# Splitting float32 weight tiles on GpSimd in four pieces, in a hybrid encoder step on one core

### Which function is being tuned?

```python
def _token_mixer(xn, lp, layer, past):
    b, t, _ = xn.shape
    proj = xn @ lp['w_in']             # (640 tokens in all, 1024) @ (1024, 7168), float32
    ...
    q = proj[..., :o1].reshape(b, t, N_HEADS, 2, QK_HEAD_DIM)
    k = proj[..., o1:o2].reshape(b, t, N_HEADS, 2, QK_HEAD_DIM)
    v = proj[..., o2:o3].reshape(b, t, N_HEADS, V_HEAD_DIM)
    xr = proj[..., o3:o4]
    gr = proj[..., o4:o5]
```

### Which lines change?

Each tile of 128 partitions x 1024 elements is split in four pieces of 256 elements a partition: high of the first quarter, low of the first quarter, high of the second, and so on. Each low piece waits for its own high piece. `split` is counted once for each tile as before, by the last low piece; the other three count in a new semaphore that nothing waits for. The two instructions of a tile become eight.

```diff
--- before.py
+++ after.py
@@ -140,7 +140,8 @@
         wl = sbe("wl", [P, KT, 5, P], F32R)
         zcol = sbe("zcol", [P, 1])
         raw_in = [sem(f"raw_in{i}") for i in range(2)]
-        highs, split, zcol_set = sem("highs"), sem("split"), sem("zcol_set")
+        highs, lows, split, zcol_set = sem("highs"), sem("lows"), sem("split"), sem("zcol_set")
+        PIECES = 4
         Q, K, V, XR, GR = range(5)
 
         ORDER = ((K, 0), (V, 0), (Q, 0), (XR, 0), (GR, 0), (K, 1), (V, 1), (Q, 1))
@@ -170,11 +171,13 @@
 
             r = raw[n_static % 2]
             pool.wait_ge(raw_in[n_static % 2], c * 16)
-            nc.gpsimd.tensor_tensor(wh[:, :, j, :], r[:, :, :], zcol[:, 0:1].rearrange("p (a b) -> p a b", a=1)
-                                    .to_broadcast([P, KT, P]), ALU.add).then_inc(highs, 1)
-            pool.wait_ge(highs, n + 1)
-            nc.gpsimd.tensor_tensor(wl[:, :, j, :], r[:, :, :], wh[:, :, j, :].bitcast(F32), ALU.subtract) \
-                .then_inc(split, 1)
+            for x in range(PIECES):
+                k = slice(x * KT // PIECES, (x + 1) * KT // PIECES)
+                nc.gpsimd.tensor_tensor(wh[:, k, j, :], r[:, k, :], zcol[:, 0:1].rearrange("p (a b) -> p a b", a=1)
+                                        .to_broadcast([P, KT // PIECES, P]), ALU.add).then_inc(highs, 1)
+                pool.wait_ge(highs, n * PIECES + (x + 1))
+                ins = nc.gpsimd.tensor_tensor(wl[:, k, j, :], r[:, k, :], wh[:, k, j, :].bitcast(F32), ALU.subtract)
+                ins.then_inc(*((split, 1) if x == PIECES - 1 else (lows, 1)))
 
         st1 = ExitStack()
         xt = sb("xt", [P, TT, D], ctx=st1)
```

### Where does the old version spend its time?

One profiled execution on the slowest core, in us unless ns is written; L12 is line 12 of the kernel. 1 busy time (PEld: TensorE's weight loads), 2 busy tenths in 40 slices (PEclk: granted clock), 3 DMA queues, 4 the chain that ended last, 5 costly groups with the idle time before them and its releaser, 6 DMA issues. The chain is left out here.

```text
span 1261.9 us, 19507 instructions
## 1 busy us (share of the span) xinstructions
PE 1093.6 (87%) x6868; PEld 787.2 (62%) x6869; DVE 540.8 (43%) x1013; ACT 268.1 (21%) x585; POOL 365.5 (29%) x221
## 2 busy tenths in 40 slices
PE   1799999899989997799989999994899999999660
PEld 1687878788877886599989996443233333333220
DVE  5425888587858875750042121116111111111016
ACT  2122433334242424521120000211000000000002
POOL 3452442516150610175664661000101110110003
PEclk9999999899989998799999999995899999999995
DMA  5361242516242420142253224925599675289976
GB/s 164 85 186 55 68 127 56 148 35 168 55 123 63 115 77 1 34 150 76 74 171 121 67 71 169 348 119 217 176 375 397 230 277 209 51 298 398 396 278 250
DMA packets 186255, 204.24 MB, mean 162 GB/s; under 512 B 13447, under 2 KB 132231, under 8 KB 186198
## 3 DMA queue, kind: packets, MB, share of 16 engines
q1 hardware_dynamic: 176582, 178.27, 42.5%
q0 software_dynamic: 3760, 12.85, 2.9%
q10 hardware_dynamic: 5856, 12.32, 2.9%
HBM read 180.27 MB, written 22.95 MB: 161 GB/s over the span
## 5 line engine op out<-in xcount | busy, mean ns | idle before, releaser
L173 POOL TENSOR_TENSOR wh<-raw,zcol 128x1024 fp32r<-128x1024 f32 x40 | 80.0, 1999 | 275.2 <-DMA raw<-in_w_in 194.7
L1703 PE MATMUL bank<-w,xe 128*64 128x512 f32 x576 | 134.0, 609 | 13.0 <-DMA w<-in_w 10.3
L597 PE MATMUL bank<-xh,wh 128*128 128x320 f32 x384 | 122.6, 319 | 0.0
L598 PE MATMUL bank<-xl,wh 128*128 128x320 f32 x384 | 119.3, 311 | 0.0
L599 PE MATMUL bank<-xh,wl 128*128 128x320 f32 x384 | 119.3, 311 | 0.0
L176 POOL TENSOR_TENSOR wl<-raw,wh 128x1024 fp32r<-128x1024 f32 x40 | 97.7, 2443 | 3.1
L1703 PEld LDWEIGHTS bank<-w,xe 128*64 128x64 f32 x576 | 40.3, 139 | 90.9 <-issue 77.0
L597 PE MATMUL bank<-wh,xh 128*128 128x256 f32 x320 | 93.5, 292 | 0.0
L598 PE MATMUL bank<-wl,xh 128*128 128x256 f32 x320 | 89.8, 280 | 0.0
L599 PE MATMUL bank<-wh,xl 128*128 128x256 f32 x320 | 89.6, 280 | 0.0
L1674 POOL TENSOR_TENSOR gate<-gate 128x1 f32<-128x1 f32 x27 | 5.2, 193 | 285.7 <-DVE idx L1780 283.3
(11 more groups left out here) (267 smaller groups left out, 2143.0 us busy)
## 6 DMA issues: line engine op xcount, KB each, us to landing
w<-in_w SPq DMA_DIRECT2D x44, 1024.0 KB, 15.6
w<-in_w SPq DMA_DIRECT2D x11, 2048.0 KB, 17.3
raw<-in_w_in SPq DMA_DIRECT2D x40, 512.0 KB, 4.5
late<-in_w SPq DMA_DIRECT2D x10, 1024.0 KB
on<-in_w SPq DMA_DIRECT2D x5, 2048.0 KB, 16.5
kc<-in_cache_k SPq DMA_DIRECT2D x8, 1024.0 KB, 6.8
vc<-in_cache_v SPq DMA_DIRECT2D x8, 1024.0 KB, 5.9
wraw<-in_w_in SPq DMA_DIRECT2D x16, 512.0 KB, 3.7
```

Source lines behind the costliest of these rows:

```text
L173: nc.gpsimd.tensor_tensor(wh[:, :, j, :], r[:, :, :], zcol[:, 0:1].rearrange("p (a b) -> p a b", a=1) .to_broadcast([P, KT, P]), ALU.add). ...
L597: nc.tensor.matmul(out, ah, bh, start=(k == 0), stop=False)
L598: nc.tensor.matmul(out, ah, bl, start=False, stop=False)
L1703: mm = nc.tensor.matmul(UPB[j * SLOT:(j + 1) * SLOT, :], xe[:, c, half * SLOT:(half + 1) * SLOT], up_rows(buf, k, k + 1)[:, 0, :, j * HF:( ...
```

### How fast was the old version?

| | before |
|---|---|
| median of 3 runs | 1267.44 us (1263.31 to 1267.51) |
| profiled execution, its own time | 1263.91 us |
| its span | 1261.9 us |
| TensorE (PE) busy | 1093.6 us, 87% |
| VectorE (DVE) busy | 540.8 us, 43% |
| GpSimd (POOL) busy | 365.5 us, 29% |
| the 40 high parts, L173 | 80.0 us, 1999 ns each |
| the 40 low parts, L176 | 97.7 us, 2443 ns each |
| high parts, shortest and longest | 1889 and 2575 ns |
| low parts, shortest and longest | 2350 and 2825 ns |
| first and last start of a high part | 19.4 and 463.6 us |

### What did the forecast say?

TensorE was taken to bound the stage, waiting mostly for VectorE, which GpSimd delays. 4 us from the first block and 7 us from the heads made about 11 us: 1267.4 - 11.4 = 1256 us, range 1247 to 1267.

### What happened to the run time?

The kernel now needs 1.0% less time.

The changed kernel takes 1252.36 us (median of 4 runs, 1250.71 to 1255.59), the kernel before 1266.22 us in the same measurement. That is 13.9 us less by the medians; the ratio is 0.9897 (95% interval 0.9869 to 0.9925). A second measurement gave 0.9890 (0.9873 to 0.9907).

What follows compares the result with a forecast made beforehand.

Steps and rivals of the forecast that it cites:

- 4 us for the first block: Setup: five VectorE operations go from 11.31 us to about 6, so the stage after starts 4 us earlier.
- 7 us for the heads: Heads: a quarter of TensorE's 30.2 us of waits, mostly for VectorE ahead of the attention-weight transposes, is saved.
- The estimate of 5 us of delay in each head: Heads: each loses some 5 us of VectorE time to waits behind running GpSimd instructions.
- The 1 to 2 us that VectorE was to give back to GpSimd: Setup: GpSimd ends near 39 us instead of 34.1, so later VectorE operations meet it and lose 1 to 2 us.
- the six added instructions: Each tile: six more GpSimd instructions cost at most 1.2 us, taking a tile from 4.3 to about 5.4 us.
- The feared case: Heads: tiles grow over 1.5 us, TensorE waits for the value tile about 2 us in seven heads; 1275 us, slower 0.08.
- the way to an even time: TensorE's waits only move elsewhere, giving an even 1264 us; chance of within half a per cent 0.22.

Runs made afterwards that it cites:

- run 53: Not a run label: in the kernel before, TensorE had run 53 matmuls in the 8 us where the changed kernel ran 41.

### Why was the prediction right, and where its terms were off?

The time came out at 1252.4 us for a forecast of 1256 within 1247 to 1267, and 13.9 us less than before for a forecast of 11.4. The direction and the mechanism held. The two terms of the sum, 4 us for the first block and 7 us for the heads, came out otherwise in the traces.

**The main cause.** Some VectorE operations that meet a running GpSimd instruction wait until it ends, so cutting GpSimd's instructions cuts VectorE's delays, and the softmax chain reaches TensorE sooner. High and low parts of 1.9 and 2.4 us became pieces of 0.61 and 0.74 us (medians); the combination of 512 attention weights fell from 2409 to 1079 ns on average and VectorE's busy time from 540.8 to 491.7 us. TensorE then waited for it 15 times and 21.0 us instead of 21 times and 30.2 us. The heads' stage runs from the first transposes of the keys to the transposes of the attention output. With pieces in the heads alone it took 444.9 us, with pieces only in the first block (where three tiles are split while VectorE normalizes the tokens) 456.3 us, with all tiles whole 458.8 us and with all in pieces 445.3 us. So the heads' stage carries most of the gain. The times agree in kind: pieces in the heads alone gave a ratio of 0.9931 (0.9914 to 0.9947), pieces in the first block alone 0.9983 (0.9969 to 0.9997).

**It is the length of the instruction, not the bytes and not the order.** With each part written in two pieces, and the same bytes, the combination took 1440 ns, between 2409 ns with whole tiles and 1079 ns with four pieces. All high pieces first and then all low ones did as well in time as the pieces in turn: ratio 0.9882 (0.9865 to 0.9898) beside 0.9890 (0.9873 to 0.9907). The Trainium skill, "SBUF — State Buffer", section "Who interferes with whom", says that VectorE and GpSimd share a pair of ports, which one of them holds for a whole instruction while the other is fully blocked. By the same section of the Trainium skill a VectorE instruction needs the pair in its two-port modes, or when it has two inputs in SBUF while the GpSimd instruction reads SBUF; one with a single input outside those modes does not contend. The trace agrees: a VectorE operation on one element, with two inputs in SBUF, took 0.53 us and ended with the GpSimd piece that it had met, while the reciprocal of 640 elements, with one input, took 4153 ns before and after.

**Step: the heads give 7 us, a quarter of TensorE's waits.** Right in kind, and too small by the traces: the stage gave 13.5 us, or 11.0 us if the other trace with whole tiles in the heads (456.3 us) is the measure. Timed, pieces in the heads alone gave 8.7 us (6.7 to 10.9), which is near the forecast; why this is less than the traces show is open. The estimate of 5 us of delay in each head was near (VectorE's busy time fell by 43.2 us over the heads' stage, 5.4 us a head), and so was the share that reaches TensorE's waits: 9.2 us, mainly the first wait of a head (1.0 to 1.2 us each, six times, and 1.9 us in the first head). What was missing is TensorE's own busy time: 5.1 us less for the same matmuls, at a mean granted clock of 0.98 instead of 0.96. Over all runs this stage's busy time was 410.0 and 407.4 us with whole tiles and 404.0 to 406.4 us wherever GpSimd's instructions were shorter. In one place the runs show the link. In the first head TensorE waited 3.08 and 3.09 us for the combination in the two kernels with whole tiles there, its granted clock then fell to 0.50 (1.2 GHz), and its next 31 matmuls took 6.00 us. With pieces it waited 0.93 to 2.81 us, the clock stayed at 1.00, and the same 31 took 4.45 us. That is 1.55 of the 5.1 us. That the rest follows from shorter waits too is not shown.

**Step: the first block gives 4 us.** This failed in its path, and by the traces in its size. VectorE's five operations that normalize the tokens did go from 11.31 to 5.06 us (6 forecast), and VectorE was done at 38.7 us instead of 45.1. The 1 to 2 us that VectorE was to give back to GpSimd did not come: from the end of the five operations to its last it took 13.1 us, and 13.2 us before. But GpSimd, which the prediction had done at 39, needed until 42.7 us: most of its pieces took 1.05 to 1.24 us each while VectorE worked beside it, not 0.61 to 0.73. The prediction priced only the six added instructions, and named this turn-taking only on its way to slower. The end of the block passed from VectorE to GpSimd, and the next stage started 2.3 us earlier, not 4. Then TensorE, after its idle wait, ran 41 matmuls in 8 us where it had run 53 before, and only 0.9 us was left at the first transposes of the keys. The timed ratios allow more: pieces in the first block alone gave 0.9983 (0.9969 to 0.9997), about 2 us, and leaving just that block whole cost 0.003 to 0.004, some 4 to 5 us, where the traces show 1 to 2 us. Its exact worth, and whether 4 us was too much, is left open.

**Why the sum still came near.** Forecast: 4 + 7 = 11 us (11.4 us was taken off, 0.4 us more than the terms give). By the traces: 0.9 + 13.5 = 14.4 us; timed: 13.9 and 14.6 us. By the traces too much for the first block and too little for the heads partly cancelled, and that is luck: a quarter of the 30.2 us of waits had no row behind it. The 1256 also stands on 1267.4 us for the kernel before, which took 1264.4 to 1266.2 us in the later measurements.

**The feared case did not come.** The way to slower was that longer tiles would make TensorE wait for the value tile. A tile did grow from 4.3 to 5.5 us (from one start to the next), as estimated, but TensorE never waited for a split: GpSimd had the room, as it idled for 182.7 us ahead of its high pieces for raw tiles to arrive. Nor did TensorE's waits only move elsewhere, the way to an even time: its idle time in the heads' stage fell by 8.4 us. The 1275 us given for the slower case is no sum of its terms: seven heads at 2 us are 14 us, and would make 1281 on 1267.4 or 1270 on the forecast.

**In the heads the trace shows nothing left.** With nearly all splitting left out (GpSimd busy for 28.6 us of the stage instead of 194.1), VectorE's busy time in the heads' stage fell by another 28 us, to 264.1 us, and the stage took 445.6 us, no less than with four pieces. So the 19.9 us that TensorE still waited there do not come from the splitting; the longest wait, 7.3 us, is the same in every run. Two pieces for each part already brought the stage to 446.8 us. The first block is another matter: with the splitting left out it ended at 36.7 us instead of 42.7, and the first transposes of the keys started 6.0 us earlier. GpSimd's own work there was gone as well, so how much of this another cutting could win is not shown.

### What carries over to other kernels?

Where a trace has VectorE operations on a few elements that take far longer than their size (here 2.32 us for two elements) and end with a GpSimd instruction, the length of that instruction is the price; shorter GpSimd instructions are worth their own cost if GpSimd has slack and VectorE's delay is on the chain to the busiest engine. Ask first how much of VectorE's delay reaches a wait of that engine: here TensorE waited 9.2 us less for the 43.2 us that VectorE saved. Look at GpSimd's own end too: in the first block the pieces' alternation with VectorE made GpSimd the last engine (42.7 us). Two pieces for each part left VectorE last there (43.2 us), and were no better: the next stage started at 43.5 us, with four pieces at 43.1.

### What did the runs show of the hardware?

- A high part took 1889 ns at the shortest for 1024 elements a partition and 606 ns for 256, so by a straight line between the two about 1.67 ns an element and 0.18 us for each instruction.
- Not every VectorE operation waited: the reciprocal of 640 elements took 4153 ns on average before and after, and the copy of a projection from PSUM 421 and 422 ns.
- When both engines want in, they take turns: GpSimd's high pieces of 0.61 us took 1.06 to 1.13 us in the setup while VectorE's operations ran between them.
- In the first head TensorE's granted clock fell to 0.50 behind an idle wait of 3.08 or 3.09 us (whole tiles), and not behind one of 2.81 us (two pieces) or 0.93 to 1.21 us (four). The fall cost 1.55 us.
- After TensorE's idle wait at the end of the first block its matmuls started 0.21 us apart, then 0.12 us. The slow part lasted 2.9 us before the change and 6.0 us after. The granted clock reads 0.50 (1.2 GHz) in the first 4 us after, but 1.00 before, and 1.00 also in the run with high pieces first, which was as slow (13 and 28 matmuls in two stretches of 4 us). At this place the pace of the matmuls tells more than the recorded clock; why the slow part is longer in some runs stays open.
